# Gathering two layers' relative-position tables straight from their copies, without a table in DRAM

## The chip, the cores and the metric

The kernel runs on one core of a Trainium2 chip. Its metric is device microseconds of one execution: 2058.63 us, the median of three runs (2057.97 to 2060.42). TensorE (PE) multiplies matrices, VectorE (DVE) and ScalarE (ACT) work on elements, GpSimd (POOL) does some elementwise work and issues transfers, SyncE (SP) issues the weight loads. All transfers run on the same 16 DMA engines; those that SP issues stand in queue q1, those that POOL issues in q0. Everything is float32, on 256 tokens of width 1024.

## The reference, cut to what matters

Two blocks run one after the other. The first has two attentions and a mixture of 32 experts, of which each token uses four. The second has two layers, each with three mixers and a gated MLP. The change concerns one mixer of these layers, the attention over a neighbourhood on a grid of 4 rows by 64 columns. Its scores get a learned bias that depends only on the distance between query and key in rows and columns:

```python
def neighbourhood_attention(q, k, v, rpb):          # rpb: (heads 8, 15, 31) for each layer
    ...
    dc = col_idx - col[:, None] + (NA_COLS - 1)      # column distance, 0..30
    ...
        dr = rs + jnp.arange(win_r) - r + (NA_ROWS - 1)   # row distance, 0..14
        bias = rpb[:, dr[None, :, None], dc[:, None, :]]
        s = jnp.einsum('bhqd,brqjhd->bhqrj', q_row, k_nb).astype(jnp.float32)
        s = s + bias.astype(jnp.float32)[None]
```

## The kernel before, in words

The kernel is written engine by engine; each engine runs its own list in the order in which the code stands, and semaphores tie the lists together. Nothing is scheduled by a program.

Three stages follow one another. **The first block's start** (to about 227 us) projects, runs two attentions and routes the tokens. **The expert stage** (about 227 to 1200 us) works through blocks of 64 token rows. Each expert has twelve units of weights of 1 MiB: units 0 to 7 of the first product, 8 to 11 of the second (`w_down`). Units 0 to 5 of an expert are first loaded into a staging place and copied by POOL into the ring (L2437); units 6 to 11 are loaded by SP straight into the ring as soon as PE has used the ones before (L745, L748). **The two layers** (about 1200 us to the end) load 1 MiB units through a ring of three slots (SP, L831). ACT and DVE split each unit into a high and a low half (L2181, L1753), and PE multiplies with both.

The bias is gathered in three steps, all issued by POOL. First each layer's `rpb` of 3720 numbers is written 64 times in a row into DRAM (`rpb_copies`, L2398, one copy for each grid column; a row is 14,880 bytes). Since copy number q is read one element earlier than the copy before it, a plain strided read with a pitch of 3719 then gives every query column its own shifted window. Second, 32 transfers (2 layers x 4 query rows x 4 key rows) read such windows, each 64 columns x 8 heads x 64 keys in runs of 256 bytes, and write a full table `neighbours` of 2 MiB for each layer into DRAM (L2410). Third, in each layer one transfer brings that layer's table into the chip's memory (`bias_l`, L2457), after PE has used the layer's first seven units (the wait on `unit_done_l`); POOL adds the mask of the column window to it in 16 instructions (L2465), and signals `bias_masked`. DVE waits for that signal before it keeps the scores of the neighbourhood attention (`keep_scores("c", ...)`, L1892 and L1893, with the helper's L1413 and L1414).

POOL's list around the change is: small loads of the first block, the copies, the 32 gathers, the bias of the experts, the copying loop over the experts, then `b_down` (L2440) and the pooling bands (L2441), a wait for the 32 gathers, and for each layer: wait for `layer_in`, load `qk_norm` and `w_pool` (L2451), wait for the seven units, load the bias table and two post-norm gains (L2457, L2460), mask, and then the MLP's gating products. The lines of the end of the expert stage in the other engines are L1294 (PE, product with `w_down`), L1214 and L1234 (PE, biases and the last scatter), L2164 (ACT) and L1741 (DVE).

Of the kernel before, what the change touches and what calls it, by code (L numbers as in the profile page):

```python
# [13 lines left out]
F32 = mybir.dt.float32  # L14
# [7 lines left out]
P = 128  # L22
T = 256
TT = T // P
# [3 lines left out]
HEADS, DH = 8, 64  # L28
# [21 lines left out]
LAYERS = 2  # L50
A_KV = 2
GRID_W, GRID_H = 64, T // 64
NA_ROWS, NA_COLS = 8, 16
RPB_ROW = 2 * NA_COLS - 1
RPB_HEAD = (2 * NA_ROWS - 1) * RPB_ROW
# [317 lines left out]
def build(nc, x_in, c_in, w_ada, b_ada, g_pre_mix, g_post_mix, w_in, b_forget, rel_bias, w_out, g_pre_ffn,  # L373
# [7 lines left out]
    with ExitStack() as ctx:  # L381
# [3 lines left out]
        def sem(name):  # L385
            return ctx.enter_context(nc.semaphore(name))
# [41 lines left out]
        def const(name, parts=slice(0, P)):  # L428
            a, n = table_at[name]
            return consts[parts, a:a + n]  # L430

        def scratch(at, n):

            return ring[:, RING * UNIT + at:RING * UNIT + at + n]
# [114 lines left out]
        bias_l = scratch(2048, 4096).rearrange("p (t h k) -> p t h k", t=TT, h=HEADS)  # L549
# [41 lines left out]
        rpb_copies = nc.dram_tensor("rpb_copies", (LAYERS, GRID_W, HEADS * RPB_HEAD), F32, kind="Internal").ap()  # L591
        neighbours = nc.dram_tensor("neighbours", (LAYERS, P, TT, HEADS, T), F32, kind="Internal").ap()
# [23 lines left out]
        table_out, rpb_out, table_in, x_mid = sem("table_out"), sem("rpb_out"), sem("table_in"), sem("x_mid")  # L616
# [10 lines left out]
        bias_l_in, bias_masked = sem("bias_l_in"), sem("bias_masked")  # L627
# [5 lines left out]
        out_done, cond_in, bdown_in, neighbours_out = (sem(n) for n in ("out_done", "cond_in", "bdown_in", "neighbours_out"))  # L633
# [1713 lines left out]
        def _(pool):  # L2347
# [38 lines left out]
            for tt in range(TT):  # L2386
                pitch = HEADS * 2 * T
# [9 lines left out]
            for layer_ in range(LAYERS):  # L2397
                pool.dma_start(rpb_copies[layer_], rpb[layer_].rearrange("h r c -> (h r c)").partition_broadcast(GRID_W))\  # L2398
                    .then_inc(rpb_out, 16)

            pool.wait_ge(rpb_out, 16 * LAYERS)
            pitch = HEADS * RPB_HEAD
            for layer_ in range(LAYERS):
                for r in range(GRID_H):
                    for rk in range(GRID_H):
                        start = layer_ * GRID_W * pitch + (rk - r + NA_ROWS - 1) * RPB_ROW + NA_COLS - 1
                        source = bass.AP(rpb_copies.tensor, start, [[pitch - 1, GRID_W], [RPB_HEAD, HEADS], [1, GRID_W]])
                        to = neighbours[layer_, GRID_W * (r % 2):GRID_W * (r % 2) + GRID_W, r // 2, :,
                                        GRID_W * rk:GRID_W * rk + GRID_W]
                        pool.dma_start(to, source).then_inc(neighbours_out, 16)  # L2410
# [31 lines left out]
            pool.wait_ge(neighbours_out, 16 * LAYERS * GRID_H * GRID_H)  # L2442
            for l in range(LAYERS):
# [6 lines left out]
                for to, source in loads:  # L2450
# [6 lines left out]
                pool.dma_start(bias_l.rearrange("p t h k -> p (t h k)"),  # L2457
                               neighbours[l].rearrange("p t h k -> p (t h k)")).then_inc(bias_l_in, 16)
                for to, source in posts:
                    pool.dma_start(to, source).then_inc(gpost_in, 16)  # L2460
                pool.wait_ge(bias_l_in, 16 * (l + 1))
                for tt in range(TT):
                    for h in range(HEADS):
                        piece = bias_l[:, tt, h, :].rearrange("p (r c) -> p r c", c=GRID_W)
                        last = pool.tensor_tensor(piece, piece, const("window").unsqueeze(1).broadcast_to(  # L2465
                            [P, GRID_H, GRID_W]), ALU.add)
# [34 lines left out]
```

## Time and profile before

| | |
|---|---|
| median of three runs | 2058.63 us |
| profiled execution | 2058.82 us |
| its span on the core | 2057.1 us |
| PE busy | 1945.1 us (95%) |
| POOL busy | 582.8 us (28%) |
| DMA traffic | 609.34 MB, 296 GB/s on average |
| packets of q1 (SP) / q0 (POOL) | 585.14 MB / 22.19 MB |

The page of the profile divides the span into 40 slices of 51.4 us. In the expert stage most slices move about 417 GB/s and the DMA engines are busy nine tenths or more; in the two layers a slice moves 118 to 211 GB/s. PE is busy nearly throughout in both, so its share alone doesn't say what a stage waits for: that is read from the chain of waits, which starts at the last instruction and goes back to what released each step.

### The profile page before, as it was taken

Reading aid. Unit: us, or ns where it says so; the run is one execution under the profiler, and the core shown is the slowest. Engines: PE = TensorE matmul, PEld = TensorE weight load, DVE = VectorE, ACT = ScalarE, POOL = GpSimd, SP = SyncE. Lnnn points to the kernel's source line nnn. Section 1 sums busy time; section 2 is a strip of 40 time slices with the busy share of each in tenths; the row PEclk is TensorE's granted clock in tenths of the full one; section 3 lists DMA queues with packets and bytes.
Section 4 is the critical chain, followed back from the end, with each engine's and each line's share of the span. In section 5 each row is a group of like instructions: output and inputs, shape, how many; then the busy total and the mean of one; then the engine's idle time right before and its main releaser. Section 6 shows DMA issues by size and latency. Waiting matters only on the chain.

```text
span 2057.1 us, 28178 instructions
## 1 busy us (share of the span) xinstructions
PE 1945.1 (95%) x10657; PEld 1195.3 (58%) x10658; DVE 902.5 (44%) x1387; ACT 721.3 (35%) x1182; POOL 582.8 (28%) x622
## 2 busy tenths in 40 slices
PE   5998899989999999999989989999999999999998
PEld 2975333323333333333323269788888798898887
DVE  4645321222111222111212257658787575576983
ACT  2544111111111111111111155755665456646662
POOL 3230244441442444244433404000333030001340
PEclk7999799999999999999999989999999999999999
DMA  9999799999998999999999965455456554554553
GB/s 342 298 352 378 275 417 418 417 419 386 376 418 324 419 417 418 364 404 419 418 417 417 415 229 186 132 160 200 144 190 211 158 190 138 164 185 135 192 189 118
DMA packets 203044, 609.34 MB, mean 296 GB/s; under 512 B 10458, under 2 KB 115054, under 8 KB 166384
## 3 DMA queue, kind: packets, MB, share of 16 engines
q1 hardware_dynamic: 197360, 585.14, 74.6%
q0 software_dynamic: 5280, 22.19, 3.1%
q8 instruction: 53, 0.87, 0.2%
q10 hardware_dynamic: 328, 0.95, 0.1%
q14 instruction: 23, 0.19, 0.0%
HBM read 607.17 MB, written 9.26 MB: 300 GB/s over the span
## 4 chain that ended last, share of the span: by engine, by line
PE 71%; DMA 10%; SPq 7%; DVE 5%; ACT 4%; issue 2%; POOL 0%; ACTq 0%; DVEq 0%
PE bank L917 21%; PE bank L1270 15%; PE bank L954 10%; PE bank L1294 8%; PE bank L956 5%; DMA ring<-in_w_down 5%; SPq L748 4%; DMA ring<-in_w_gate_up 3%; PE bank L1221 2%; SPq L741 2%; PE bank L1234 1%; PE bank L1024 1%; PE bank L1262 1%; DVE split L1753 1%; DMA side<-in_w_gate_up 1%
## 5 line engine op out<-in xcount | busy, mean ns | idle before, releaser
L1270 PE MATMUL bank<-ring,qkv 128*64 128x512 f32 x2240 | 495.8, 597 | 20.4 <-DMA ring<-in_w_gate_up 15.6
L1270 PEld LDWEIGHTS bank<-ring,qkv 128*64 128x64 f32 x2240 | 155.9, 137 | 342.3 <-issue 297.7
L1753 DVE TENSOR_TENSOR split<-ring,split 128x2048 fp32r<-128x2048 f32 x104 | 249.8, 2402 | 115.4 <-ACT split L2181 115.4
L954 PE MATMUL bank<-hT_both,split 128*128 128x512 f32 x800 | 283.7, 399 | 6.7 <-DVE split L1753 6.7
L1294 PE MATMUL bank<-ring,qkv 128*64 128x512 f32 x1120 | 252.7, 597 | 10.1 <-DMA ring<-in_w_down 9.8
L2181 ACT ACTIVATE split<-ring 128x2048 fp32r<-128x2048 f32 x104 | 199.2, 1916 | 130.9 <-PE bank L917 126.1
L956 PE MATMUL bank<-hT_both,split 128*128 128x256 f32 x800 | 224.6, 281 | 0.0
L1741 DVE SCALAR_TENSOR_TENSOR out_halves<-bank,small,out_halves 64x512 fp32r<-64x512 f32 x70 | 52.5, 750 | 347.7 <-ACT out_halves L2164 347.2
L1727 DVE TENSOR_SCALAR qkv<-bank 128x512 f32<-128x512 f32 x35 | 24.2, 691 | 411.6 <-PE bank L1270 411.6
L2153 ACT ACTIVATE qkv<-qkv 128x512 f32<-128x512 f32 x35 | 22.1, 631 | 510.4 <-DVE qkv L1727 510.4
L954 PEld LDWEIGHTS bank<-hT_both,split 128*128 128x128 f32 x800 | 150.9, 189 | 44.6 <-DVE split L1753 8.0
L2473 POOL TENSOR_TENSOR gated_hi<-probs 128x512 fp32r<-128x512 f32 x22 | 31.0, 1408 | 501.0 <-ACT probs L2317 501.0
L1294 PEld LDWEIGHTS bank<-ring,qkv 128*64 128x64 f32 x1120 | 75.3, 137 | 162.7 <-issue 123.1
L956 PEld LDWEIGHTS bank<-hT_both,split 128*128 128x128 f32 x800 | 151.8, 190 | 0.0
L2164 ACT ACTIVATE out_halves<-bank,small 64x512 fp32r<-64x512 f32 x70 | 47.8, 682 | 242.4 <-PE bank L1294 241.9
L917 PE MATMUL bank<-split,hT_both 128*128 128x256 f32 (+1 forms) x864 | 118.4, 298 | 6.8 <-DVE hT_both L1763 4.7
L2436 POOL TENSOR_TENSOR small<-small 128x1 f32<-128x1 f32 x186 | 35.8, 192 | 303.2 <-issue 179.4
L917 PEld LDWEIGHTS bank<-split,hT_both 128*128 128x128 f32 x864 | 112.1, 193 | 11.8 <-issue 8.0
L2437 POOL COPY ring<-probs 128x2048 f32<-128x2048 f32 x62 | 117.1, 1889 | 0.0
L2430 POOL TENSOR_TENSOR small<-small 128x1 f32<-128x1 f32 x31 | 6.0, 195 | 272.7 <-PE bank L1270 264.0
L1221 PE MATMUL bank<-htok,mixT 128*64 128x512 f32 x288 | 71.5, 618 | 0.9 <-DVE mixT L1691 0.9
L917 PE MATMUL bank<-split,gated_hi 128*128 128x512 f32 x224 | 70.8, 390 | 0.4 <-issue 0.3
(363 smaller groups left out, 3117.2 us busy)
## 6 DMA issues: line engine op xcount, KB each, us to landing
ring<-in_w_down SPq DMA_DIRECT2D x150, 1024.0 KB, 18.0
ring<-in_w_gate_up SPq DMA_DIRECT2D x70, 1024.0 KB, 19.2
probs<-in_w_gate_up SPq DMA_DIRECT2D x62, 1024.0 KB, 18.0
ring<-in_w_in SPq DMA_DIRECT2D x58, 1024.0 KB, 5.4
ring<-in_w_up SPq DMA_DIRECT2D x44, 1024.0 KB, 5.1
qkv<-in_w_gate_up SPq DMA_DIRECT2D x31, 1024.0 KB, 20.6
consts<-in_w_gate_up SPq DMA_DIRECT2D x31, 1024.0 KB, 20.9
side<-in_w_gate_up SPq DMA_DIRECT2D x31, 1024.0 KB, 17.8
```

The source lines that it names most:

```text
L748: sp.dma_start(rows_unit(u), wdn[:, 2 * (u - KC):2 * (u - KC) + 2, :]).then_inc(landed_moe[u], 16)
L917: last = pe.matmul(out, a[a_half], b[b_half], start=start and i == 0, stop=stop and i == 2)
L954: pe.matmul(b[:, :].rearrange("p (h t) -> p h t", h=2), w_high[:, k, rows], hT_both[:, :, k, :], start=(k == 0), stop=False, skip_group_ch ...
L956: last = pe.matmul(b[:, T:2 * T], w_low[:, k, rows], hT_hi[:, k, :], start=False, stop=(k == KC - 1), skip_group_check=True)
L1221: last = pe.matmul(rows_bank[CAP * j:CAP * j + CAP, :], sel[:, tt, :], htok[:, tt, 512 * j:512 * j + 512], start=(tt == 0), stop=(tt == TT ...
L1270: last = pe.matmul(hidden[q][CAP * j:CAP * j + CAP, :], xgT[:, k % 4, k // 4, :], unit_at(k)[:, c:c + 512], start=False, stop=(k == KC - 1 ...
L1294: last = pe.matmul(rows_bank[CAP * half:CAP * half + CAP, :], actT[:, f % 4, f // 4, :], rows_unit(KC + v)[:, c, 512 * half:512 * half + 5 ...
L1741: last = dve.scalar_tensor_tensor(out=y_halves[there, half, :], in0=banks[6][here, :], scalar=slot_gate[here, bass.ds(i, 1)], in1=y_halves ...
L1753: dve.tensor_tensor(low, unit_at(u % RING_L), high.bitcast(F32), ALU.subtract).then_inc(low_done, 1)
L2164: last = act.activation(y_halves[here, half, :], banks[6][here, :], ACT.Copy, scale=slot_gate[here, bass.ds(i, 1)])
L2181: act.activation(split_halves(u, l)[0], unit_at(u % RING_L), ACT.Copy).then_inc(high_done, 1)
L2437: pool.tensor_copy(unit_at(u), staged_at[u]).then_inc(landed_moe[u], 1)
```

## The change

The 32 gathers into DRAM and the table `neighbours` are gone. The copies of `rpb` are still written to DRAM, but no longer early in the first block: POOL issues them behind `b_down` and the bands, after its last copy of expert weights. In each layer, in place of one transfer of 2 MiB, 16 transfers of 128 KiB gather the windows straight from the copies into `bias_l`; each half of the tokens has a semaphore of its own, and the masking of a half waits for that half's eight transfers.

```diff
-        neighbours = nc.dram_tensor("neighbours", (LAYERS, P, TT, HEADS, T), F32, kind="Internal").ap()
...
-        bias_l_in, bias_masked = sem("bias_l_in"), sem("bias_masked")
+        bias_l_in, bias_masked = [sem(f"bias_l_in{tt}") for tt in range(TT)], sem("bias_masked")
...
-            for layer_ in range(LAYERS):
-                pool.dma_start(rpb_copies[layer_], rpb[layer_].rearrange("h r c -> (h r c)").partition_broadcast(GRID_W))\
-                    .then_inc(rpb_out, 16)
-
-            pool.wait_ge(rpb_out, 16 * LAYERS)
-            pitch = HEADS * RPB_HEAD
-            for layer_ in range(LAYERS):
-                for r in range(GRID_H):
-                    for rk in range(GRID_H):
-                        start = layer_ * GRID_W * pitch + (rk - r + NA_ROWS - 1) * RPB_ROW + NA_COLS - 1
-                        source = bass.AP(rpb_copies.tensor, start, [[pitch - 1, GRID_W], [RPB_HEAD, HEADS], [1, GRID_W]])
-                        to = neighbours[layer_, GRID_W * (r % 2):GRID_W * (r % 2) + GRID_W, r // 2, :,
-                                        GRID_W * rk:GRID_W * rk + GRID_W]
-                        pool.dma_start(to, source).then_inc(neighbours_out, 16)
             pool.wait_ge(h_ready, 3)
...
             pool.dma_start(const("bands"), shape_table[:, bands_from:bands_from + bands_n]).then_inc(bands_in, 16)
-            pool.wait_ge(neighbours_out, 16 * LAYERS * GRID_H * GRID_H)
+            for layer_ in range(LAYERS):
+                pool.dma_start(rpb_copies[layer_], rpb[layer_].rearrange("h r c -> (h r c)").partition_broadcast(GRID_W))\
+                    .then_inc(rpb_out, 16)
+            pool.wait_ge(rpb_out, 16 * LAYERS)
             for l in range(LAYERS):
...
-                pool.dma_start(bias_l.rearrange("p t h k -> p (t h k)"),
-                               neighbours[l].rearrange("p t h k -> p (t h k)")).then_inc(bias_l_in, 16)
+                pitch = HEADS * RPB_HEAD
+                for tt in range(TT):
+                    for r in (2 * tt, 2 * tt + 1):
+                        for rk in range(GRID_H):
+                            start = l * GRID_W * pitch + (rk - r + NA_ROWS - 1) * RPB_ROW + NA_COLS - 1
+                            source = bass.AP(rpb_copies.tensor, start, [[pitch - 1, GRID_W], [RPB_HEAD, HEADS], [1, GRID_W]])
+                            to = bias_l[GRID_W * (r % 2):GRID_W * (r % 2) + GRID_W, tt, :, GRID_W * rk:GRID_W * rk + GRID_W]
+                            pool.dma_start(to, source).then_inc(bias_l_in[tt], 16)
                 for to, source in posts:
                     pool.dma_start(to, source).then_inc(gpost_in, 16)
-                pool.wait_ge(bias_l_in, 16 * (l + 1))
                 for tt in range(TT):
+                    pool.wait_ge(bias_l_in[tt], 16 * 2 * GRID_H * (l + 1))
                     for h in range(HEADS):
```

On POOL, between the last loads of the first block (`small<-in_b_router`) and the end of the expert loop (`qkv<-in_b_down` is the first transfer behind it), before the change:

```order
L2396 DMA small<-in_b_router 128x32
L2398 DMA rpb_copies<-in_rpb 64x3720 x2
L2410 DMA neighbours<-rpb_copies 64x8x64 [waits rpb_out]
L2410 DMA neighbours<-rpb_copies 64x8x64 x31
L2412 DMA qkv<-in_b_gate_up 128x512 [waits h_ready]
...
L2440 DMA qkv<-in_b_down 32x1024 [waits landed_moe5]
L2441 DMA consts<-shape_table 128x2048
L2451 DMA ring<-in_qk_norm_q 128x64 [waits layer_in,neighbours_out]
```

The same stretch after the change:

```order
L2395 DMA small<-in_b_router 128x32
L2397 DMA qkv<-in_b_gate_up 128x512 [waits h_ready]
...
L2425 DMA qkv<-in_b_down 32x1024 [waits landed_moe5]
L2426 DMA consts<-shape_table 128x2048
L2428 DMA rpb_copies<-in_rpb_2 64x3720 x2
L2439 DMA ring<-in_qk_norm_q_2 128x64 [waits layer_in,rpb_out]
```

The two copies have moved past the whole expert loop, to the place behind the bands (`consts<-shape_table`), and the layers' first loads wait for them.

On POOL, the bias of one layer before the change:

```order
L2457 DMA ring<-neighbours 128x4096 [waits unit_done_l]
L2460 DMA side<-in_norm_mix_post 128x1024
L2460 DMA side<-in_norm_ffn_post 128x1024
L2465 TENSOR_TENSOR ring<-ring,consts 128x256 [waits bias_l_in]
L2465 TENSOR_TENSOR ring<-ring,consts 128x256 x15
```

and after it:

```order
L2452 DMA ring<-rpb_copies 64x8x64 [waits unit_done_l]
L2452 DMA ring<-rpb_copies 64x8x64 x15
L2454 DMA side<-in_norm_mix_post_2 128x1024
L2454 DMA side<-in_norm_ffn_post_2 128x1024
L2459 TENSOR_TENSOR ring<-ring,consts 128x256 [waits bias_l_in0]
L2459 TENSOR_TENSOR ring<-ring,consts 128x256 x7
L2459 TENSOR_TENSOR ring<-ring,consts 128x256 [waits bias_l_in1]
L2459 TENSOR_TENSOR ring<-ring,consts 128x256 x7
```

One issue has become 16, the two post-norm loads stand behind all of them, and the 16 mask additions (`ring<-ring,consts`) are split in two halves with a wait each. The order on the other engines is as it was.

## Rows read from the trace of the kernel before

**Rows 1.** Chain from 60 to 230 us: start us, us, what.

```profile
95.49 34.75 PE bank L917 x288
```

**Rows 2.** POOL's timeline, 60 to 240 us: start us, us, instruction, [idle before <-releaser].

```profile
79.19 1.03 POOL L2398 DMA_DIRECT2D rpb_copies<-in_rpb  x2
98.83 20.90 POOL L2410 DMA_DIRECT2D neighbours<-rpb_copies  x31 [18.60 <-DMA rpb_copies<-in_rpb]
128.46 0.68 POOL L2410 DMA_DIRECT2D neighbours<-rpb_copies  x1 [8.74 <-issue]
202.24 0.57 POOL L2412 DMA_DIRECT2D qkv<-in_b_gate_up  x1 [73.09 <-DVE htok L1604]
```

**Rows 3.** Chain at the end of the expert stage, 1090 to 1310 us.

```profile
1165.06 26.74 DMA ring<-in_w_down
...
1195.33 1.92 ACT split L2181
...
1197.27 2.29 DVE split L1753
```

**Rows 4.** POOL's timeline, 1100 to 1300 us.

```profile
1176.65 0.56 POOL L2441 DMA_DIRECT2D consts<-shape_table  x1
1206.94 0.55 POOL L2451 DMA_DIRECT2D ring<-in_qk_norm_q  x1 [29.74 <-DVE x L1438]
...
1250.83 0.53 POOL L2457 DMA_DIRECT2D ring<-neighbours  x1 [42.05 <-PE bank L917]
...
1260.36 19.36 POOL L2465 TENSOR_TENSOR ring<-ring,consts 128x256 f32<-128x256 f32 x16 [7.95 <-DMA ring<-neighbours]
```

**Rows 5.** PE's timeline, 1180 to 1216 us.

```profile
1180.77 1.19 PE L1234 MATMUL bank<-out_halves 128*128 128x512 f32 x4
...
1191.84 1.94 PE L1294 MATMUL bank<-ring,qkv 128*64 128x512 f32 x8 [0.65 <-DMA ring<-in_w_down]
1193.71 3.94 PE L1214 MATMUL bank<-qkv,mixT 32*128 32x512 f32 x8
1197.58 2.08 PE L1234 MATMUL bank<-out_halves 128*128 128x512 f32 x4
```

**Rows 6.** Queues, 1180 to 1184 us: packets, MB, share of 16 engines.

```profile
q0 software_dynamic: 148, 0.99, 64.8%
q1 hardware_dynamic: 144, 0.57, 39.9%
```

**Rows 7.** DMA issues, 1175 to 1200 us: KB each, median us to landing.

```profile
consts<-shape_table POOLq DMA_DIRECT2D x1, 1024.0 KB, 8.9
```

**Rows 8.** Queues, 91 to 94 us, while the copies were written.

```profile
DMA packets 202, 1.27 MB, mean 422 GB/s; under 512 B 34, under 2 KB 120, under 8 KB 124
...
q0 software_dynamic: 102, 1.18, 95.2%
```

**Rows 9.** Stretches: length, busy of PE, PEld, DVE, ACT, POOL, PEclk, DMA share, GB/s.

```profile
1185.00:1190.00 5.00, 4.51 (x22) 1.40 (x22) 0.00 (x0) 2.13 (x4) 0.00 (x0) 1.00 1.03 409
```

**Rows 10.** The same by 2 us, where PE's granted clock falls.

```profile
1194.00:1196.00 2.00, 2.00 (x6) 0.78 (x6) 0.55 (x1) 1.96 (x3) 0.00 (x0) 1.00 1.10 348
1196.00:1198.00 2.00, 2.00 (x5) 0.76 (x4) 1.68 (x3) 1.24 (x1) 0.00 (x0) 0.76 1.10 348
```

**Rows 11.** Line L2410, the 32 gathers: ns min/median/max, then us to landing.

```profile
L2410 POOL DMA_DIRECT2D neighbours<-rpb_copies x32: 681/681/713, 98.8 to 128.5; - x32
...
DMA to landing us min/median/max: 3.3/5.3/8.8
```

**Rows 12.** DVE's timeline around the neighbourhood scores, layer 0.

```profile
1293.89 0.06 DVE L1413 MEMSET small<- 128x1 f32 x1 [4.05 <-PE bank L1024]
```

**Rows 13.** DVE's and POOL's timelines in layer 1.

```profile
1715.53 0.06 DVE L1413 MEMSET small<- 128x1 f32 x1 [4.05 <-PE bank L1024]
...
1681.99 19.35 POOL L2465 TENSOR_TENSOR ring<-ring,consts 128x256 f32<-128x256 f32 x16 [7.98 <-DMA ring<-neighbours]
```

**Rows 14.** DMA issues, 1250 to 1262 us: weights beside the bias table.

```profile
ring<-in_w_in SPq DMA_DIRECT2D x2, 1024.0 KB, 12.9
```

More of the change, by code:

```diff
@@ L632, in build @@
         conv_in, conv_ready, gelu_ready = sem("conv_in"), sem("conv_ready"), sem("gelu_ready")
-        out_done, cond_in, bdown_in, neighbours_out = (sem(n) for n in ("out_done", "cond_in", "bdown_in", "neighbours_out"))
+        out_done, cond_in, bdown_in = (sem(n) for n in ("out_done", "cond_in", "bdown_in"))
         hidden_done, down_done = moe_used[KC - 1], moe_used[MOE_UNITS - 1]
```

## The prediction

> **What bounds the kernel now.** I read the chain of waits in two stretches first, because the change takes work from one end of the expert stage and adds work at the other. In the first block the chain is PE's own products (34.75 us without a break from 95.49 to 130.24) [rows 1]; no transfer and no instruction of POOL stands in it from 60 to 230 us. The reader is to see there that POOL's transfers of that time are beside the path. At the end of the expert stage the chain runs through a transfer: the last unit of `w_down`, issued at 1165.06, lands 26.74 us later, at 1191.8; PE waits for it (0.65 us), multiplies, and ACT and DVE go on at 1195.33 and 1197.27 with the first weights of the layers [rows 3, 5]. The next view is the stretches: from 1185 to 1190 us the DMA engines are full (share 1.03) at 409 GB/s [rows 9]. So here a byte more is time more. Last come the timelines of POOL and DVE, for the slack of what is moved.
>
> **What is removed, early.** Two copies and 32 gathers go from POOL between 79.19 and 129.1 us, with POOL's waits of 18.60 and 8.74 us among them [rows 2]. POOL's next work is at 202.24 and had been waited for 73.09 us on DVE [rows 2], so nothing of POOL gets earlier. The DMA engines lose 1.9 MB of copies and 4.2 MB of gathers, about 14.5 us of their time at 422 GB/s [rows 8]; but PE waits for no transfer there, and the loads are released by PE's progress. Gain: 0. If that cover were gone, 14.5 us would be the upper end of a gain; I use it for a rival.
>
> **What is added at the end of the expert stage.** The two copies are now issued behind the bands, so from about 1177.2 us. Their size is 2 x 64 x 14,880 bytes = 1.905 MB. They stand in POOL's queue behind the bands, which are issued at 1176.65 and land after 8.9 us, at 1185.55 [rows 4, 7]. At that time SP's queue still has the last part of `w_down` to bring, until 1191.8: 6.25 us x 409 GB/s = 2.56 MB [rows 3, 9]. The two queues share the engines. Which share POOL's gets is read from the bands: from 1180 to 1184 us it moved 0.99 MB, SP's queue 0.57 MB, so 63% went to POOL's [rows 6]. The copies are done before the last `w_down` unit as soon as POOL's queue gets 1.905 / (1.905 + 2.56) = 43%. Then the unit is late by the whole time of the copies: 1.905 MB / 409 GB/s = 4.66 us, or 4.51 us at the 422 GB/s that the same copies reached when they were alone [rows 8, 9]. I take 4.6. The bounds: 0 if the copies are served only behind the unit, 4.7 if they are served before it. With a share below 43% a part of the 4.6 us falls on the layer's first weights, queued behind `w_down`. ACT takes these at 1195.33, 3.5 us after the unit's landing, and DVE's 2.29 us for the low half stands in the chain [rows 3]; one 1 MiB unit needs about 2.6 us at 409 GB/s, so 0.9 us of slack is there and then that part counts too. A gain is excluded: bytes are added to full engines and no byte near them goes.
>
> What follows moves as a whole: PE had no slack at the unit (it waited 0.65 us for it) [rows 5].
>
> **The new wait.** POOL now waits for the copies where it waited for the 32 gathers. Queued behind are `qk_norm` and `w_pool`, which DVE and PE need, then the bias and the post-norm gains. The copies move 1.905 MB at 63% of 409 GB/s in 7.4 us, so they end near 1193, with some 2 us more for the landing; POOL's next transfer went out at 1206.94, when DVE released it [rows 4]. 12 us of cover: cost 0. Without the cover POOL's loads would be late by as much as the copies exceed it.
>
> **The bias in each layer.** One issue becomes 16. The early gathers have the same shape and the same runs of 256 bytes: 31 issues in 20.90 us [rows 2], 0.681 us each, and 5.3 us (at most 8.8) from issue to landing [rows 11]. Their target was DRAM, here it is the chip's memory; that form the trace doesn't show. By these rows the 8 transfers of the first half are issued by 1250.83 + 5.4 = 1256.3 and land by 1261.6 to 1265.1; those of the second half by 1261.7 + 5.3 to 8.8 = 1267.0 to 1270.5. The masking took 19.36 us for 16 additions [rows 4], 9.7 us a half. From the first half's landing on it ends at 1281.0 to 1284.5, and the second half is there before its turn. Before, it ended at 1260.36 + 19.36 = 1279.72 [rows 4]. DVE keeps the first score at 1293.89, released by PE [rows 12]: 9.4 to 12.9 us are left. Should POOL also stall once, as it did for 8.74 us after 31 issues [rows 2], 0.7 to 4.2 us are left. In layer 1 the masking ended at 1681.99 + 19.35 = 1701.34 and DVE came at 1715.53 [rows 13], the same 14.2 us. Cost 0; its lower end is 0 too, since nobody waited for the bias before. The bounds of the landing are far apart only if runs of 256 bytes behave otherwise in the chip's memory.
>
> Beside it SP's weights: two units took 12.9 us beside the bias and the post-norm gains [rows 14]. The bytes of the bias stay 2 MiB, but now at most 131,072 bytes per 0.681 us = 192 GB/s, which leaves SP's queue more than half of 409 GB/s. I count 0. The post-norm gains are issued 10.4 us later and read only behind the gates and the branches.
>
> On rule and row: the rows above show transfers of 128 KiB in flight beside each other, an issue every 0.681 us while each takes 5.3 us [rows 2, 11]. The Trainium skill ("DMA: Bandwidth & Descriptors", section "Rules for kernel authors") speaks against this change: many small transfers are to be put together into one. Its fit in "Anatomy of one DMA" gives about 2.0 us plus bytes / 436 GB/s for one, an estimate of 2.3 us each and 37 us for 16 if none overlapped, with which the masking would end a few us behind DVE in each layer. The rows bear out the overlap and not this sum.
>
> **The sum.** The profiled execution took 2058.82 us (span 2057.1, and 1.7 us around it); + 4.6 = 2063.4. It stands 0.2 us above the median of the runs, so I predict 2063.2 for a median.
>
> **Rivals.** (1) *Not slower: the copies hide.* If POOL's queue begins the copies only when `w_down` is through, the last unit lands as before. The DMA engines are free soon after 1200 us and POOL has 12 us before it needs the copies. For it: even the bands needed 8.9 us for their 1 MiB [rows 7]. Against it: once moving, POOL's queue took 63% [rows 6], and the copies are in the queue before 1180. It decides if the copies start after about 1190; time 2058.6, and 2061 if half of them come before. (2) *PE's clock falls earlier.* The granted clock was 1.00 until 1196 us and then fell, 0.76 from 1196 to 1198 [rows 10]. If the longer waits between `w_down` units bring the fall forward, the same four products take 2.08 instead of 1.19 us, 1.75 times as long [rows 5]; on the last unit's 1.94 us and L1214's 3.94 us that is at most 4.4 us more. Half of it: 2065.4; all: 2067.6. Against it: the fall may come at another time with no cost. (3) *The bias comes late.* If the 16 gathers ran one behind the other, at the shortest landing of 3.3 us [rows 11], they would end at 1250.83 + 52.8 = 1303.6, the second half's masking 9.7 us later, 19.4 us behind DVE; twice: 39 us, 2102. The point from which it decides is a last landing after 1284. Against it stand the 31 gathers in 20.90 us. (4) *The early relief counts.* If the expert stage's stream of weights started earlier by the 14.5 us, the time would be 2058.8 - 14.5 + 4.6 = 2049. Against it: the chain shows no transfer before 230 us.
>
> **How the numbers follow.** Forecast 0.60, rival 1 0.20, rival 2 0.11, rival 3 0.04, rival 4 0.05. The forecast's own range is 2062.0 to 2064.5, from the two rates and the small slack of the layer's first weights. What a measurement of this kernel can tell from no change is about 0.2%, 4.1 us, so "slower" begins at 2062.8. Of the forecast three quarters lie above that (0.45), with rivals 2 and 3 0.60; the rest of the forecast and rival 1 make 0.35 for no change; rival 4 is 0.05. The range that leaves out rivals 3 and 4 and the far end of rival 2 is 2058.0 to 2067.5.
>
> **What the profile of the changed kernel would show.** Right: POOL's queue carries the 1.9 MB between about 1185 and 1193 us; the last `w_down` lands near 1196.4 and PE's waits before L1294 grow by 4.6 us in sum; from there all is later by that much, and the stretch from there to the end keeps its length. The chain before 230 us is as it was. In each layer 16 issues 0.68 us apart, DVE's first neighbourhood score still released by PE. Wrong: DVE waiting for POOL there (rival 3); a first block that is shorter (rival 4); `w_down` landing at 1191.8 (rival 1); a granted clock below 1.00 before the last L1294 (rival 2).

## The result and the profile after

The changed kernel takes 2066.04 us, the median of 11 runs (2062.26 to 2068.36); the kernel before, on the same chip, 2058.24 us (2055.84 to 2060.42). The ratio is 1.0034, 95% interval [1.0025, 1.0043]: 7.0 us slower, 5.1 to 8.9. Timed twice more beside the experiments the ratio was 1.0024 [1.0011, 1.0037] and 1.0035 [1.0023, 1.0047]. The profiled execution of the changed kernel took 2068.36 us, with a span of 2066.6 against 2057.1 before.

In the first 230 us the chain is what it was. Its row for PE's products now reads 34.75 us from 95.67, before 34.75 from 95.49 [rows 1], although the copies and gathers are gone from it and the traffic is 605.14 MB in place of 609.34. PE arrives at the last scatter product of the expert stage (L1220, before L1221) at 1182.82 us, 0.9 us later than before. In the profiles of the experiments below, whose expert stage is the same work, this point lay anywhere from 1177.6 to 1181.7 us; that is the spread of a run, and I measure from this point on. Line numbers up to POOL's section are one lower than before. Two rows of PE in the kernel before, which [rows 5] leave out (start, length, line, operation, count, and in brackets the idle time and what ended it):

```profile
1181.89 1.94 PE L1221 MATMUL bank<-htok,mixT 128*64 128x512 f32 x8
...
1189.26 1.94 PE L1294 MATMUL bank<-ring,qkv 128*64 128x512 f32 x8 [0.49 <-DMA ring<-in_w_down]
```

L1214 followed at 1193.71 [rows 5], 11.82 us behind L1221. The changed kernel's PE there:

```profile
1182.82 1.94 PE L1220 MATMUL bank<-htok,mixT 128*64 128x512 f32 x8
...
1186.05 1.94 PE L1293 MATMUL bank<-ring,qkv 128*64 128x512 f32 x8
1191.73 3.68 PE L1293 MATMUL bank<-ring,qkv 128*64 128x512 f32 x8 [3.75 <-DMA ring<-in_w_down]
1195.80 4.50 PE L1293 MATMUL bank<-ring,qkv 128*64 128x512 f32 x16 [0.39 <-DMA ring<-in_w_down]
1200.23 3.69 PE L1213 MATMUL bank<-qkv,mixT 32*128 32x512 f32 x8
```

L1213 begins at 1200.23, 17.41 us behind L1220: 5.6 us more than before. PE idles 3.75 us for a transfer where its longest such wait was 0.65 [rows 5], and L1293's eight matmuls take 3.68 us where they took 1.94. The chain of waits names the transfer, here the `w_down` unit before the last one: issued at 1161.44, it lands 34.32 us later, where the same unit had taken 28.65. The last one, issued at 1165.94, lands after 32.38 us, at 1198.32, where it had taken 26.74 [rows 3]; PE's weight loads (PEld) wait for it and begin at 1198.37:

```profile
1161.44 34.32 DMA ring<-in_w_down
```
```profile
1198.37 0.20 PEld L1293 LDWEIGHTS bank<-ring,qkv 128*64 128x64 f32 x4 [0.78 <-DMA ring<-in_w_down]
```

The queues from 1184 to 1190 us (packets, MB, share of the engines' time) and the stretches (busy time of each engine, then the granted clock, the engines' share, GB/s):

```profile
q0 software_dynamic: 179, 1.85, 72.6%
q1 hardware_dynamic: 177, 0.67, 27.5%
```

```profile
1186.00:1188.00 2.00, 1.98 (x10) 0.48 (x8) 0.00 (x0) 1.83 (x2) 0.00 (x0) 1.00 1.03 438
1188.00:1190.00 2.00, 0.00 (x0) 0.00 (x0) 0.00 (x0) 0.25 (x2) 0.00 (x0) 1.00 0.86 364
1190.00:1192.00 2.00, 0.27 (x2) 0.27 (x4) 0.00 (x0) 0.00 (x0) 0.00 (x0) 0.62 1.01 406
1192.00:1194.00 2.00, 2.00 (x6) 0.50 (x6) 0.00 (x0) 0.00 (x0) 0.00 (x0) 0.50 0.99 223
1194.00:1196.00 2.00, 1.61 (x6) 0.20 (x4) 0.00 (x0) 0.00 (x0) 0.00 (x0) 0.50 0.86 318
1196.00:1198.00 2.00, 2.00 (x8) 0.47 (x6) 0.00 (x0) 0.00 (x0) 0.00 (x0) 0.67 1.04 392
```

From 1188 to 1190 PE did nothing; in the next stretches the clock is 0.62 and 0.50, so PE ran at its lower level, 1.2 GHz, for some six microseconds after that idle time. The engines moved 223 and 318 GB/s in the two stretches behind the copies, half to three quarters of what they moved before them.

POOL (its new wait is in the second row, the gathers and the masks of layer 0 in the last three):

```profile
1178.11 1.01 POOL L2428 DMA_DIRECT2D rpb_copies<-in_rpb  x2
1213.44 0.55 POOL L2439 DMA_DIRECT2D ring<-in_qk_norm_q  x1 [34.32 <-DVE x L1437]
...
1257.58 10.86 POOL L2452 DMA_DIRECT2D ring<-rpb_copies  x16 [42.30 <-PE bank L916]
...
1269.53 5.61 POOL L2459 TENSOR_TENSOR ring<-ring,consts 128x256 f32<-128x256 f32 x8
1277.35 11.90 POOL L2459 TENSOR_TENSOR ring<-ring,consts 128x256 f32<-128x256 f32 x8 [2.21 <-DMA ring<-rpb_copies]
```

POOL's wait for the copies doesn't show: what released it at 1213.44 is DVE, as before at 1206.94 [rows 4]. In layer 0 the masks end at 1289.25, and DVE's first neighbourhood score comes at 1302.06, in layer 1 at 1726.84, both released by PE; the masks of layer 1 were done at 1717.83:

```profile
1302.06 0.06 DVE L1412 MEMSET small<- 128x1 f32 x1 [4.06 <-PE bank L1023]
```
```profile
1726.84 0.06 DVE L1412 MEMSET small<- 128x1 f32 x1 [4.05 <-PE bank L1023]
```
```profile
1696.37 21.46 POOL L2459 TENSOR_TENSOR ring<-ring,consts 128x256 f32<-128x256 f32 x16 [0.36 <-DMA ring<-rpb_copies]
```

One thing in layer 0 is new. DVE's small operation on 128x8 numbers (L1417) comes twice in this place, with 0.24 and 0.63 us before; the second now took 3.85 us and ended within 0.05 us of POOL's first eight masks (1269.53 + 5.61 = 1275.14). What followed was late, and PE waited 1.19 us for the low half of a weight:

```profile
1271.33 3.85 DVE L1417 TENSOR_SCALAR small<-small 128x8 f32<-128x8 f32 x1
```
```profile
1281.91 11.75 PE L916 MATMUL bank<-split,hT_both 128*128 128x256 f32 x96 [1.19 <-DVE split L1752]
```

### The profile page after: what moved, and what is told of

The parts are those of the page before. It is cut to its first block, busy times and chain, and to the rows that moved or that the text cites. A ratio compares the mean times of both kernels' runs of the same rounds, so it can differ in the third digit from the quotient of the medians.

```text
span 2066.6 us, 28176 instructions
## 1 busy us (share of the span) xinstructions
PE 1948.3 (94%) x10657; PEld 1199.1 (58%) x10658; DVE 906.2 (44%) x1387; ACT 721.2 (35%) x1182; POOL 582.4 (28%) x620
## 2 busy tenths in 40 slices
DMA packets 202756, 605.14 MB, mean 293 GB/s; under 512 B 10426, under 2 KB 115022, under 8 KB 166352
## 4 chain that ended last, share of the span: by engine, by line
PE 71%; DMA 11%; SPq 7%; DVE 6%; ACT 4%; issue 2%; POOL 0%; ACTq 0%; DVEq 0%
PE bank L916 21%; PE bank L1269 15%; PE bank L953 10%; PE bank L1293 8%; PE bank L955 5%; DMA ring<-in_w_down 5%; SPq L747 4%; DMA ring<-in_w_gate_up 3%; PE bank L1220 2%; SPq L740 2%; DVE split L1752 2%; PE bank L1233 1%; PE bank L1261 1%; DMA side<-in_w_gate_up 1%; ACT split L2180 1%
## 5 line engine op out<-in xcount | busy, mean ns | idle before, releaser
L1293 PE MATMUL bank<-ring,qkv 128*64 128x512 f32 x1120 | 255.5, 602 | 13.5 <-DMA ring<-in_w_down 13.2
L1293 PEld LDWEIGHTS bank<-ring,qkv 128*64 128x64 f32 x1120 | 75.7, 138 | 168.4 <-issue 123.8
L1220 PE MATMUL bank<-htok,mixT 128*64 128x512 f32 x288 | 71.5, 618 | 0.9 <-DVE mixT L1690 0.9
```

The source lines that it names most:

```text
L1220: last = pe.matmul(rows_bank[CAP * j:CAP * j + CAP, :], sel[:, tt, :], htok[:, tt, 512 * j:512 * j + 512], start=(tt == 0), stop=(tt == TT ...
L1293: last = pe.matmul(rows_bank[CAP * half:CAP * half + CAP, :], actT[:, f % 4, f // 4, :], rows_unit(KC + v)[:, c, 512 * half:512 * half + 5 ...
```

## The experiments

The theory on trial (A): the copies' 1.905 MB, where they now stand, delay the last `w_down` unit, and that is the loss. Rivals: (B) the 16 gathers in each layer cost it, through DVE and POOL; (C) the price is fixed, by a queue's start or the clock, whatever the size. Kernels that ran together shared a chip and its runs of the kernel before: medians 2058.02 us (29 runs) for the first four, 2057.97 (35) for the next four, 2059.06 (22) for the last three. The measure that separates them best is one distance in the trace, from the start of the last scatter product (L1220) to the start of the bias product behind `w_down` (L1213), the same in both kernels and free of what happens elsewhere. Beside it stands the landing of the last `w_down` unit, also counted from the start of L1220: 9.91 us in the kernel before.

**The changed kernel again, and its copies early.** The second has only this edit against the changed kernel, so it keeps the gathers in the layers:

```diff
+            for layer_ in range(LAYERS):          # back in the first block
+                pool.dma_start(rpb_copies[layer_], ...).then_inc(rpb_out, 16)
...
             pool.dma_start(const("bands"), ...).then_inc(bands_in, 16)
-            for layer_ in range(LAYERS):
-                pool.dma_start(rpb_copies[layer_], ...).then_inc(rpb_out, 16)
             pool.wait_ge(rpb_out, 16 * LAYERS)
```

> The changed kernel once more, beside the next three on the same chip. Both theories: 7 us above the kernel before (2062 to 2068 in single runs). Theory A (the copies at the end of the expert stage cost 4.6 us of DMA time, a granted clock of 0.50 while PE waits adds about 1 us, and in layer 0 a small DVE instruction that stands still while POOL masks adds 1.2 us) expects these three in the second trace too: PE's waits before its products with w_down sum to about 4 us and the clock falls before the last of them. If the clock stays at 1.00 there in this trace, or the small DVE instruction takes its usual 0.2 to 0.6 us, then that part is not in every execution, and the scatter of the runs is explained in part by it.

> The changed kernel, but the two copies are issued in the first block, where the kernel before had them; POOL still waits for them only ahead of the layers. The 16 gathers for each layer stay. Theory A (the place of the copies): the last w_down lands as before, and of the 7 us at most the 1.2 us of the small DVE instruction in layer 0 is left: 2058.2 to 2059.5. Rival B (the 16 gathers of 256-byte runs in each layer cost the time): 2063 to 2066, as the changed kernel.

Measured: the changed kernel 2063.08 us (ratio 1.0024 [1.0011, 1.0037]), with 17.49 us from L1220 to L1213; DVE's small operation took 0.48 us in this profile, so its 3.85 us are not in every execution. With the copies early 2056.57 us, 0.9989 [0.9977, 1.0002], 11.70 us; the time lies 1.6 us below what its theory expected, but the interval holds no change. PE there:

```profile
1179.49 1.94 PE L1220 MATMUL bank<-htok,mixT 128*64 128x512 f32 x8
...
1186.76 1.94 PE L1293 MATMUL bank<-ring,qkv 128*64 128x512 f32 x8 [0.39 <-DMA ring<-in_w_down]
1189.32 1.94 PE L1293 MATMUL bank<-ring,qkv 128*64 128x512 f32 x8 [0.63 <-DMA ring<-in_w_down]
1191.19 3.69 PE L1213 MATMUL bank<-qkv,mixT 32*128 32x512 f32 x8
```

The waits are those of the kernel before, 0.39 and 0.63 us, and the layers still gather 16 times each. So B falls: the gathers cost nothing that can be measured.

**Half of the copies late, and twice.** In one only the second layer's copy stays late; in the other both copies are made a second time behind the late ones, to memory that nothing reads:

```diff
+            pool.dma_start(rpb_copies[0], ...)    # early; late only rpb_copies[1]
```
```diff
             ...                                   # late, behind the two copies
+            for layer_ in range(LAYERS):
+                pool.dma_start(late_copies[layer_], rpb[layer_]...).then_inc(rpb_out, 16)
+            pool.wait_ge(rpb_out, 16 * 2 * LAYERS)
```

> The changed kernel, but only layer 1's copy (0.95 MB) is issued behind the bands; layer 0's is issued in the first block. Theory A: half of the bytes, so 2.3 us at w_down, a shorter wait of PE in which the clock may stay at 1.00, and 1.2 us in layer 0: 2061.5 to 2062.5. Rival C (a fixed price: the loss comes with the clock's fall or with the new wait, not with the bytes): 2064 to 2066 as with both copies, or none at all.

> The changed kernel with the two copies written twice behind the bands, the second time to DRAM that nobody reads: 3.81 MB in place of 1.905. Theory A: about 4.5 us more than the changed kernel, partly at w_down and partly at the layer's first weights, with the clock at 0.50 for longer: 2069 to 2072. Rival C (a fixed price): 2065 to 2066 as the changed kernel.

Measured: half 2061.07 us, 1.0014 [1.0002, 1.0026], 13.88 us on the distance. Twice 2072.02 us, 1.0057 [1.0037, 1.0077], 23.22 us. The first lies 0.4 us below its expected range, the second at the upper end of its own. Half, and then twice:

```profile
1177.65 1.94 PE L1220 MATMUL bank<-htok,mixT 128*64 128x512 f32 x8
...
1184.53 1.94 PE L1293 MATMUL bank<-ring,qkv 128*64 128x512 f32 x8 [1.72 <-DMA ring<-in_w_down]
1187.08 1.94 PE L1293 MATMUL bank<-ring,qkv 128*64 128x512 f32 x8 [0.61 <-DMA ring<-in_w_down]
1189.66 1.94 PE L1293 MATMUL bank<-ring,qkv 128*64 128x512 f32 x8 [0.65 <-DMA ring<-in_w_down]
1191.53 4.00 PE L1213 MATMUL bank<-qkv,mixT 32*128 32x512 f32 x8
```

```profile
1178.48 1.94 PE L1221 MATMUL bank<-htok,mixT 128*64 128x512 f32 x8
...
1187.31 3.68 PE L1294 MATMUL bank<-ring,qkv 128*64 128x512 f32 x8 [3.67 <-DMA ring<-in_w_down]
1196.72 5.05 PE L1294 MATMUL bank<-ring,qkv 128*64 128x512 f32 x16 [5.72 <-DMA ring<-in_w_down]
1201.70 3.70 PE L1214 MATMUL bank<-qkv,mixT 32*128 32x512 f32 x8
```

The loss grows with the bytes, +2.1, +5.6 and +11.4 us for 0.95, 1.905 and 3.81 MB: C falls. It isn't quite proportional, 2.2, 2.9 and 3.0 us for each MB. With half of them every L1293 still runs at 1.94 us, so a loss is there without a slower clock.

**The kernel before, with late copies beside its own.** Its early copies, its table and its bias loads all stay:

```diff
             pool.dma_start(const("bands"), ...)
+            for layer_ in range(LAYERS):
+                pool.dma_start(late_copies[layer_], rpb[layer_]...).then_inc(rpb_out, 16)
+            pool.wait_ge(rpb_out, 16 * 2 * LAYERS)
```

> The kernel before, with its early copies, its table in DRAM and its bias loads kept, and the same 1.905 MB of copies made a second time, into memory that nothing reads, behind the bands. Theory (the late copies' bytes delay the last w_down unit): about 5 to 7 us slower than the kernel before, so 2063 to 2065 us, with a transfer wait of 3 to 4.5 us at the first matmuls of the last w_down unit, as in the changed kernel. Rival (the loss comes from the gathers in the layers or from the bias that is waited for in halves): within 1.5 us of the kernel before, 2057 to 2059.5 us.

Measured: 2064.90 us, 1.0028 [1.0018, 1.0039], 18.06 us on the distance. The copies alone make the whole loss:

```profile
1179.02 1.94 PE L1222 MATMUL bank<-htok,mixT 128*64 128x512 f32 x8
...
1187.17 1.94 PE L1295 MATMUL bank<-ring,qkv 128*64 128x512 f32 x8 [3.00 <-DMA ring<-in_w_down]
1191.80 5.35 PE L1295 MATMUL bank<-ring,qkv 128*64 128x512 f32 x16 [2.69 <-DMA ring<-in_w_down]
1197.08 3.69 PE L1215 MATMUL bank<-qkv,mixT 32*128 32x512 f32 x8
```

**The copies moved on, one wait for the bias, the bands moved.** In the first the copies stand behind `layer_in` and the loads of `qk_norm` and `w_pool`, with POOL's wait for them. The second has them early, and POOL waits for both halves before its first mask. The third is the second with the bands, too, behind those loads:

```diff
                 for to, source in loads:
                     pool.dma_start(to, source).then_inc(params_in, 16)
+                if l == 0: ...                    # first: the two copies; third: the bands
...
                 for tt in range(TT):
                     pool.wait_ge(bias_l_in[tt], 16 * 2 * GRID_H * (l + 1))
+                for tt in range(TT):              # second and third
                     for h in range(HEADS):
```

> The changed kernel with the copies moved again, behind the wait for layer_in and the loads of qk_norm and w_pool, where the expert weights have all landed. Theory: the last w_down unit waits no more than in the kernel before (under 1 us at any step), the clock stays at 1.00 there, and the time is 2056 to 2059 us. Rival (1.905 MB cost their transfer time wherever they lie, here ahead of layer 0's weights and bias): 2061 us or more, with a PE wait on a load or on the bias in layer 0.

> The kernel with the copies early and the gathers in the layers, where POOL now waits for both halves of the bias before its first mask instead of for one half before each eight masks. If the 3.85 us of VectorE's small 128x8 operation in one layer of the changed kernel came from where POOL's masks happen to lie, then all 16 masks move some 1 to 2 us later, and that operation may meet them or not: the time stays within 2 us of the variant with early copies, 2055 to 2058.5 us. Rival (the halves are what lets the attention start in time): PE waits for the masked bias in a layer, 2060 us or more.

> As the variant before it, with the bands' load, too, moved out of the expert stage's end to behind the loads of layer 0's parameters. Theory (each byte that is queued beside the last w_down unit delays it): the waits of about 0.4 and 0.6 us on that unit go, and the time falls by 0.5 to 2.5 us against the variant with early copies, 2053.5 to 2056.5 us. Rival (the bands are late for layer 0, where PE waits for them): 2059 us or more, with a PE wait on the bands' load.

Measured: 2058.62 us, 1.0007 [0.9997, 1.0018]; 2058.33 us, 0.9999 [0.9989, 1.0009]; 2057.36 us, 0.9995 [0.9984, 1.0006]. The distances are 11.77, 11.80 and 10.24 us. So the same 1.905 MB cost nothing 31 us further on (issued at 1206.05, 26.5 us behind L1220 instead of 4.7 us ahead of it), and without the bands' 1.05 MB the last unit isn't waited for at all:

```profile
1206.05 1.05 POOL L2438 DMA_DIRECT2D rpb_copies<-in_rpb  x2
```

```profile
1177.73 1.94 PE L1220 MATMUL bank<-htok,mixT 128*64 128x512 f32 x8
...
1180.95 7.09 PE L1293 MATMUL bank<-ring,qkv 128*64 128x512 f32 x32
1187.97 3.73 PE L1213 MATMUL bank<-qkv,mixT 32*128 32x512 f32 x8
```

The third missed its expected range by 0.9 us. The 1.6 us that it gains there are smaller than what its 12 runs can tell; no version here beats the kernel before by a measured margin. The one wait for both halves made no difference either.

**The changed kernel with one wait, with the bands moved, and a third time.** The same two edits, with the copies late:

> The changed kernel, copies late as there, but POOL waits for both halves of the bias before its first mask, so that its masks begin some 6 us later and VectorE's small 128x8 operation never falls on them. Theory (what PE lost in layer 0 in one execution, 1.2 us, came from that meeting): no 128x8 operation of more than 1 us, no PE wait on the low half of a weight in layer 0, and 2062 to 2064 us, 0 to 2 us less than the changed kernel beside it. Rival (the meeting cost nothing that counts, or the later masks cost as much): the same time as the changed kernel, 2063 to 2066.5 us.

> The changed kernel with the bands' 1.05 MB moved behind the loads of layer 0's parameters, so that 1.905 - 1.05 = 0.86 MB more than before lie beside the last w_down unit. Theory (bytes beside the last unit are what counts, whosever they are): from the start of the last block's scatter product to the start of the bias product behind w_down 13.5 to 14.5 us (11.8 before, 17.4 changed), and 2059.5 to 2062 us, like half of the copies late. Rival (the copies cost what they do by their form, rows of 14,880 bytes, and not by bytes beside the unit): 17 us there and 2063 us or more.

> The changed kernel once more, beside the two before it, for their times and for whether VectorE's 128x8 operation is held in layer 0. Theory: 2063 to 2066 us, 17.4 us from the last scatter product to the bias product, and a 128x8 operation of over 3 us in some executions only. Rival (the first profile's 3.85 us was a single event): no operation of over 1 us here, and the times without a second group above 2066 us.

Measured: 2062.33 us, 1.0022 [1.0013, 1.0031]; 2062.42 us, 1.0016 [1.0007, 1.0025]; and the changed kernel 2065.54 us, 1.0035 [1.0023, 1.0047]. The distances are 17.16, 14.63 and 17.30 us. With the bands out of the way the distance is 2.8 us above that of before, instead of 5.5; distance and time lie slightly above the ranges expected for them. Against the variant with the bands moved and the copies early, the copies make the last unit land 5.4 us later (12.73 against 7.33), about as much as with the bands in place (5.5 to 5.7). So the bytes of both add up, and the bands' share is 2.6 us. But bytes are not all: 0.86 MB more cost 2.8 us here, 0.95 MB only 2.1 us with half of the copies, and here the engines' rate fell behind the two copies, to 268 and 315 GB/s.

The first and the third show what the clock costs. PE's products, with one wait, and the weight loads of its last unit; then the changed kernel:

```profile
1177.75 1.94 PE L1220 MATMUL bank<-htok,mixT 128*64 128x512 f32 x8
...
1186.76 8.22 PE L1293 MATMUL bank<-ring,qkv 128*64 128x512 f32 x24 [3.85 <-DMA ring<-in_w_down]
1194.91 3.69 PE L1213 MATMUL bank<-qkv,mixT 32*128 32x512 f32 x8
```
```profile
1192.67 0.14 PEld L1293 LDWEIGHTS bank<-ring,qkv 128*64 128x64 f32 x2 [0.50 <-DMA ring<-in_w_down]
```

```profile
1177.72 1.94 PE L1220 MATMUL bank<-htok,mixT 128*64 128x512 f32 x8
...
1186.75 3.42 PE L1293 MATMUL bank<-ring,qkv 128*64 128x512 f32 x8 [3.87 <-DMA ring<-in_w_down]
1190.61 1.94 PE L1293 MATMUL bank<-ring,qkv 128*64 128x512 f32 x8 [0.44 <-DMA ring<-in_w_down]
1193.15 1.94 PE L1293 MATMUL bank<-ring,qkv 128*64 128x512 f32 x8 [0.60 <-DMA ring<-in_w_down]
1195.02 3.69 PE L1213 MATMUL bank<-qkv,mixT 32*128 32x512 f32 x8
```

With the one wait 24 matmuls in a row take 8.22 us, at a clock of 0.50 for most of it, and PE waits once, 3.85 us; in the changed kernel's third profile only the first eight are slow, and PE waits three times, 4.91 us in sum. L1213 starts at nearly the same distance, but not for the same reason. In the third profile the last unit lands 15.38 us behind the start of L1220 and PE begins it within 0.05 us, so there the clock cost nothing: the slow products lie in the time in which PE would have waited. With one wait it lands earlier, after 14.85 us, and its weights are loaded at 1192.67, but PE is still at the slow products before it and begins it 0.50 us after its landing; that is what the clock cost. Whether the one wait gains by sparing DVE the meeting with POOL's masks stays open: its ratio overlaps that of the changed kernel, whose profile beside it had no such meeting either (L1417 0.76 us).

All runs together, with the difference of the last unit's landing to the 9.91 us of before, and of the distance to its 11.82 us:

| | late bytes more than before | landing | distance | time by the ratio, with interval |
|---|---|---|---|---|
| bands moved, copies early | -1.05 MB | -2.6 us | -1.6 us | -1.0 us (-3.3 to 1.2) |
| copies early | 0 | -0.1 | -0.1 | -2.3 (-4.7 to 0.4) |
| copies early, one wait | 0 | 0.0 | 0.0 | -0.2 (-2.3 to 1.9) |
| copies behind `layer_in` | 0 | -0.1 | 0.0 | 1.4 (-0.6 to 3.7) |
| changed, bands moved | 0.86 | 2.8 | 2.8 | 3.3 (1.4 to 5.1) |
| half of the copies late | 0.95 | 2.1 | 2.1 | 2.9 (0.4 to 5.4) |
| changed, one wait | 1.905 | 4.9 | 5.3 | 4.5 (2.7 to 6.4) |
| changed, first set | 1.905 | 5.6 | 5.6 | 7.0 (5.1 to 8.9) |
| changed, again | 1.905 | 5.7 | 5.7 | 4.9 (2.3 to 7.6) |
| changed, third | 1.905 | 5.5 | 5.5 | 7.2 (4.7 to 9.7) |
| before, with late copies | 1.905 | 5.4 | 6.2 | 5.8 (3.7 to 8.0) |
| twice late | 3.81 | 11.3 | 11.4 | 11.7 (7.6 to 15.9) |

In every row the distance of one profiled execution lies inside the interval of the time.

## Why the prediction was right, point by point

**The copies at the end of the expert stage.** The mechanism was the one forecast, and its place, sign and cause are shown by undoing it, by halving and doubling it, and by adding it alone to the kernel before. Its size was a little short: 4.6 us forecast, 5.5 measured (5.3 to 5.7 in the four profiles with the copies late behind the bands). The term that was too small is 1.905 MB / 409 GB/s. From the start of L1220 to the landing of the last unit, in the kernel before, in the changed kernel and in its third profile:

```profile
1181.89:1191.80 9.91, 8.70 (x41) 2.87 (x40) 2.04 (x4) 3.61 (x6) 0.00 (x0) 1.00 1.03 402
```
```profile
1182.82:1198.32 15.50, 11.26 (x41) 3.25 (x40) 2.04 (x4) 3.61 (x6) 0.00 (x0) 0.78 1.00 377
```
```profile
1177.72:1193.10 15.38, 10.41 (x41) 3.06 (x40) 2.04 (x4) 3.61 (x6) 0.00 (x0) 0.89 1.02 392
```

By time and rate that is 3.98, 5.84 and 6.03 MB; the second profile has 15.58 us at 390 GB/s, 6.07 MB. So the rate was lower than before, which makes 1.0, 0.5 and 0.4 us in the three profiles (an estimate: what their bytes take more than at 402 GB/s), and in the second and third 2.09 and 2.04 MB more than before went ahead of the landing, not 1.905. The fall lies right behind the copies, 223 and 318 GB/s in the first profile, 305 and 303 in the third. The engines were not idle then: from 1192 to 1194 us 118 packets of SP's queue filled 99% of their time, 0.27 us each. With half of the copies there is no fall (406 and 403 GB/s from 1184 to 1188 us, 0.15 us a packet in the first of these stretches), and the loss, 2.1 us, is below the 2.3 us of 0.95 MB / 409 GB/s. It isn't PE's clock either: with the bands moved the rate fell at a granted clock of 1.00. Why it falls behind both copies no run shows.

**The share of POOL's queue.** I took 63% from the bands [rows 6]; POOL's queue got 1.85 of 2.52 MB, 73%, from 1184 to 1190. The rows say why: the two queues moved 179 and 177 packets, as many each, but POOL's are 10.3 KB on average and SP's 3.8. From 1182 to 1184 in the kernel before, it was 74 packets against 67, of 8.2 and 4.0 KB. The Trainium skill ("DMA: Bandwidth & Descriptors", section "Queues, rings and completion order") says that an engine takes turns between queues packet by packet, which both traces bear out. It changed nothing in the sum, since any share above 43% delays the unit by all of the copies.

**Rival 2, the clock.** Its sign was there, a granted clock below 1.00 ahead of the last L1293: in each profile of the changed kernel eight of its matmuls took 3.4 to 3.7 us instead of 1.94, after 3.7 to 3.9 us of idle PE. Its price wasn't: in these three profiles PE began the last unit within 0.05 us of its landing and took 1.9 us for it, as before. The slow products only took the place of waiting, so the sign that I gave, PE's waits 4.6 us longer in sum, didn't come: they grew by 3.0, 3.8 and 3.8 us. In two variants the clock cost something: 0.5 us with one wait, and about 0.8 us in the kernel before with late copies, where PE began the last unit 0.2 us after its landing and took 2.5 us for it.

**The other rivals.** Copies that hide behind `w_down` (1) are refuted by the landings, 1192.6 us for the second copy and 1198.3 for the last unit; a bias that comes late (3) by PE's release of DVE's scores in both layers; the early relief (4) by the variants with the copies early and behind `layer_in`, which keep the time of the kernel before (0.9989 and 1.0007) though the early gathers, and in the second the early copies too, are gone.

**The new wait.** As forecast: the second copy landed 14.0 us after its issue, at 1192.6, where I had put some 1195, and POOL's next step waited for DVE until 1213.44.

**The bias in the layers.** 16 issues in 10.86 us, 0.68 each, as forecast. The masks of layer 0 ended 31.7 us after the first issue (forecast 30.2 to 33.7), 12.8 us ahead of DVE's use, and 9.0 us in layer 1. The variant with early copies gathers in the same way and loses nothing. The Trainium skill ("DMA: Bandwidth & Descriptors", section "Rules for kernel authors") speaks against many small transfers, as weighed in the prediction. The masks bear it out a little: with one transfer they ended 28.9 us behind its issue [rows 4], 2.8 us sooner. But nobody waited for them, so the 16 transfers cost no time here. One side effect I missed: the masks begin 12.0 us behind the first issue instead of 9.5, and so 1.8 us ahead of DVE's small operation instead of 4.3. In one of three profiles of the changed kernel DVE stood 3.85 us and PE lost 1.2 us; with twice the copies late it stood 3.89 us and PE lost 1.4. With the same 1.8 us between them the variant with half of the copies had 0.40 us, so the distance alone doesn't decide it. "Cost 0" was therefore wrong by up to a microsecond in some executions; how often, the runs don't tell. Nor is the whole of it seen to last: from the start of L1213 to DVE's first score of layer 0 it is 101.8 and 102.4 us in the two profiles with that wait, and 100.2 to 101.7 in all others.

**From 4.6 to the measured time.** 5.5 us at the unit, and up to 1.2 in layer 0, give 2063.9 to 2065.1 on 2058.4, the mean of the three medians of the kernel before that were timed beside the changed one; its three medians were 2066.04, 2063.08 and 2065.54. Two of them lie above the forecast's own range (2062.0 to 2064.5), where rival 2 had its times, 2065.4 to 2067.6; the wider range held because it covered both. That isn't the rival's merit, since the clock cost nothing in the three profiles. The two profiles differ by more, 9.5 us of span: 0.9 ahead of L1220, 5.6 at the unit, 1.2 in layer 0. Of the rest the changed kernel loses 3.6 us up to layer 1's scores (1726.84 against 1715.53 [rows 13]) and has 1.8 back by the end, in stretches whose work is the same. That is within the spread of single executions: from the start of L1213 to the end of the span it is 863.4 us before and 866.4 after, but 866.9 in the kernel before with late copies, whose layers are those of the kernel before, and 864.4 to 867.4 in the variants with the copies behind `layer_in` and early.

## What to carry to other kernels

A transfer that nobody is waiting for isn't free where another queue is on the path: add its bytes to that queue's remaining bytes and divide by the rate of that stretch, which gave 4.6 of 5.5 us here, since the rate fell as well. Put it where the engines have room, which here was 31 us later. Moving work out of an early stretch gains nothing if the chain there holds no transfer. And measure such an effect by a distance between two fixed instructions in the trace: it told 1.6 us apart where a dozen timed runs could not.

## What the runs showed of the hardware

Two queues shared the engines by packets, not by bytes, so the queue with rows of 14,880 bytes took 73 to 78% from one with 4 KB packets: from 1186 to 1188 us it moved 0.68 of 0.87 MB with 46 packets against 49. When the larger stream ended, the rate stayed at 223 to 318 GB/s for about 4 us before it came back to 392 and more, though the engines were busy for 86 to 99% of that time. Behind 0.95 MB of copies it didn't fall.

A DVE operation on 1024 numbers took 3.85 and 3.89 us while POOL ran eight additions back to back, and ended within 0.05 us of the last of them. The Trainium skill ("SBUF — State Buffer", section "SBUF: two separate sides") calls the port pair that these two engines share an exclusive lock, which the one that starts first has for its whole instruction. One of these masks takes 0.73 to 0.75 us when it meets nobody, so here DVE stood for several of them; in another profile its operation was done after 0.76 us, in the middle of them. What decides between the two, and whether that lock is the cause, no run shows.
